# Row-tile order at every border between the six parts of a three-block transformer kernel

## The edit

The last two chunks of every part that ends in the residual sum go through a new `border`: row tile 0 of both chunks, then row tile 1 of both, with the steps of the norm set between them. The first up unit of each feed-forward part is computed by rows (`first_unit`), copied out by ScalarE, and turned by eight transposes into banks 4 and 5 (`up_copy`, `up_turn`). In a feed-forward part chunks 0 to 6 still go down behind up units 2 to 8, none goes down behind unit 9, and chunks 7 to 10 go down after the last up unit (10), the last two of them in the border. The chain of the last head group is started fewer steps after its unit, and the third mixer's key turn (`sc5`) three steps later.

```diff
@@ plan
-            if i > 1:
-                out.append((down, layer, [2 * i - 4, 2 * i - 3], r(0, D)))
+            for d in range(7, 11) if i == 12 else range(i - 2, i - 1) if 1 < i < 9 else ():
+                out.append((down, layer, [2 * d, 2 * d + 1], r(0, D)))
...
-PREP = 1
-WAITS = ((4, 1), (6, 1))
...
@@ Schedule.first_unit
-        for si, tt in ((0, 0), (1, 0), (0, 1), (1, 1)):
+        self.add("tok", u, 0, 0, 0)
+        self.add("tok", u, 0, 0, 1)
+        self.add("tok", u, 1, 0, 0)
+        self.second_tile(m, 0)
+        self.add("tok", u, 1, 0, 1)
+        self.second_tile(m, 2)
+        for si in range(2):
             for half in range(2):
-                self.add("tok", u, si, tt, half)
-                if tt == 1 and half == 1:
+                self.add("tok", u, si, 1, half)
+                if half == 1:
                     self.split(ns[si] + RING)
-                if tt == 1:
-                    self.pump()
-            if tt == 0:
-                self.second_tile(m, 2 * si)
+                self.pump()
         return u
+    def prepare(self):
+        if self.late:
+            self.hurry()
+    def border(self, ka, ca, kb, cb, ready=lambda: None):
+        m = self.norms
+        self.norms += 1
+        more = m < 6
+        na = self.next_slot()
+        self.crossed.add(na)
+        self.ends.append(na)
+        def quarter(n, tt, hf):
+            self.add("wide", n, tt, hf, *((ka, self.at[ca]) if n == na else (kb, self.at[cb])), False, n != na, "x")
+        for hf in range(2):
+            quarter(na, 0, hf)
+            self.pump()
+        ready()
+        nb = self.next_slot()
+        for hf in range(2):
+            quarter(nb, 0, hf)
+            self.pump(hf == 0)
+            self.add("residual", m, 0, hf)
+            if more:
+                self.add("square", m, 0, hf)
+        if more:
+            self.add("root", m, 0)
+            self.add("scale", m, 0, 0)
+            self.add("scale", m, 0, 1)
+        quarter(na, 1, 0)
+        quarter(na, 1, 1)
+        self.split(na + RING)
+        self.prepare()
+        quarter(nb, 1, 0)
+        self.add("residual", m, 1, 0)
+        if more:
+            for ci in range(4):
+                self.add("high", m, 0, ci)
+                if ci < 2:
+                    self.add("low", m, 0, ci)
+                if ci == 1:
+                    self.add("square", m, 1, 0)
+        quarter(nb, 1, 1)
+        self.split(nb + RING)
+        self.add("residual", m, 1, 1)
+        if more:
+            self.add("square", m, 1, 1)
+            self.add("low", m, 0, 2)
+            self.add("low", m, 0, 3)
+            self.add("root", m, 1)
+            self.prepare()
+            self.add("scale", m, 1, 0)
+            self.add("scale", m, 1, 1)
+    def summed(self, m, q):
+        return 4 * self.ends[m - 1] + (3, 4, 7, 8)[q]
...
@@ Schedule.wide
     def wide(self, kbase, chunk, first, last, emptied):
         n = self.next_slot()
-        if last and emptied == "x":
-            self.ends.append(n)
         for tt in range(2):
             for hf in range(2):
                 self.add("wide", n, tt, hf, kbase, chunk, first, last, emptied)
                 if tt == 1 and hf == 1:
                     self.split(n + RING)
-                self.pump(not last or 2 * tt + hf < PREP)
+                self.pump(not last or not tt + hf)
@@ Schedule.mixer
     def mixer(self, a, m, between=lambda: None):
         ng, nT = a.ng, a.nT
-        self.norm(between, True)
+        if m == 0:
+            self.norm(between, True)
         turned, vals, units = [], [0, 0], qk_units(ng)
         pair, q = [0], [0]
@@ -423,7 +483,8 @@
             def go():
                 self.add("qk_sum", a, n)
                 yield
-                yield
+                if hg < 3:
+                    yield
                 self.add("qk_rope", a, n, u, early)
...
                     end = i == 3 and j == len(units) - 1
-                    heads(u, p, q[0], i, WAITS[ng == 3][end], end)
+                    heads(u, p, q[0], i, 1 if end else 3 if i == 3 else 6 if ng == 3 else 4, end)
                     q[0] += 1
-        for i in range(4):
+        for i in range(2):
             self.until((a.name, i))
-            self.wide(2 * i, self.at[a.name, i], i == 0, i == 3, "x")
+            self.wide(2 * i, self.at[a.name, i], i == 0, False, "x")
+        self.until((a.name, 2))
+        self.border(4, (a.name, 2), 6, (a.name, 3), lambda: self.until((a.name, 3)))
         self.drain()
     def ffn(self, f, m):
-        self.norm()
-
         def rows(i):
             for part in range(5 if f.conv else 4):
                 self.add(("up0", "up1", "up2", "up3", "up4")[part if f.conv or not part else part + 1], f, i)
@@ -485,22 +546,36 @@
                     self.over.add((f.name, i))
                 yield
-        for i in range(13):
-            if i < 11:
-                f.units[i] = self.unit(m, (4 + 2 * (i % 2), 5 + 2 * (i % 2)), True)
-                f.chunks[i] = self.chunk((f.name, i))
-                g = rows(i)
-                next(g)
-                self.hiq.append(g)
-            if i > 1:
-                d = i - 2
-                self.until((f.name, d))
-                self.wide((2 * d) % 8, f.chunks[d], d == 0, d == 10, "x")
-                f.freed[d] = self.slot
+        def turned_rows():
+            self.add("up_copy", f, 1)
+            yield
+            self.add("up_turn", f)
+            yield from rows(0)
+        f.units[0] = self.first_unit(m, (0, 1))
+        self.add("up_copy", f, 0)
+        f.chunks[0] = self.chunk((f.name, 0))
+        self.hiq.append(turned_rows())
+        def down(d):
+            self.until((f.name, d))
+            self.wide((2 * d) % 8, f.chunks[d], d == 0, False, "x")
+            f.freed[d] = self.slot
+        for i in range(1, 11):
+            f.units[i] = self.unit(m, (4 + 2 * (i % 2), 5 + 2 * (i % 2)), True)
+            f.chunks[i] = self.chunk((f.name, i))
+            g = rows(i)
+            next(g)
+            self.hiq.append(g)
+            if 1 < i < 9:
+                down(i - 2)
+        down(7)
+        down(8)
+        self.until((f.name, 9))
+        self.border(2, (f.name, 9), 4, (f.name, 10), lambda: self.until((f.name, 10)))
     def third(self, c, m):
@@ Schedule.third
-        self.norm(split=True)
...
             self.add("sc4", c)
-            yield
-            yield
+            for _ in range(5):
+                yield
             self.add("sc5", c, self.pt("kT"))
...
-        ks = [self.chunk(("m", j)) for j in range(4)]
+        ks = [self.chunk(("merged", j)) for j in range(4)]
         for j in range(2):
             self.add("m_turn", c, j, self.pt(("m", j)), ks[j])
-        for i in range(4):
-            self.wide(2 * i, ks[i], i == 0, i == 3, "x")
+        for i in range(2):
+            self.wide(2 * i, ks[i], i == 0, False, "x")
             if i == 0:
                 for j in range(2, 4):
                     self.add("m_turn", c, j, self.pt(("m", j)), ks[j])
+        self.border(4, ("merged", 2), 6, ("merged", 3))
...
+def up_sums(K, f, i):
+    if i == 0:
+        return K.bank[4:6], (K.S["turned"], f.m // 2 + 1)
+    return [K.bank[b] for b in K.sched.units[f.units[i]][1]], (K.S["slot"], unit_end(K, f.units[i]))
...
@@ scalar_program
+    def up_copy(f, tt):
+        W.wait_ge(S["slot"], 4 * sched.units[f.units[0]][0] + 4 * tt + 4)
+        s.activation(f.rows[:, tt, :], K.bank[tt], ACT.Copy).then_inc(S["rows"], 1)
...
@@ vector_program, residual
-            W.wait_ge(S["slot"], 4 * sched.ends[m - 1] + 2 * tt + hf + 1)
+            W.wait_ge(S["slot"], sched.summed(m, 2 * tt + hf))
...
@@ tensor_program
+    def up_copy(f, tt):
+        read[tt] = [(S["rows"], 2 * (f.m // 2) + tt + 1)]
+    def up_turn(f):
+        W.wait_ge(S["rows"], 2 * (f.m // 2) + 2)
+        claim(4, 5)
+        for n in range(4):
+            for tt in range(2):
+                o = (n % 2) * SEQ + tt * P
+                t = pe.transpose(K.bank[4 + n // 2][:, o:o + P], f.rows[:, tt, n * P:n * P + P], K.ident)
+        t.then_inc(S["turned"], 1)
```

More of the change, by code:

```diff
@@ L879, in ffn_views @@
     f.name, f.m, f.conv, f.cw = name, m, cw is not None, cw
+    f.rows = by2(K.arena[:, 2048:3072])
     f.Y = [K.arena[:, 1024 * i:1024 * i + 1024].rearrange("p (n t) -> p n t", n=4) for i in range(2)]
@@ L898, in build @@
                                    "hi", "lo", "slot", "pt", "rot", "nt", "xnew", "sqd", "root", "pow", "scaled", "xh", "xl", "hh", "hl",
-                                   "cv", "tapped", "fsilu", "fmul", "v_own")}
+                                   "cv", "tapped", "fsilu", "fmul", "v_own", "rows", "turned")}
         K.x = sb("x", [P, 2, D])
@@ L931, in build @@
         s.ffn(FC, 5)
-        for tt in range(2):
-            for hf in range(2):
-                s.add("residual", 6, tt, hf)
         assert s.slot == len(slots), (s.slot, len(slots))
@@ L1215, in turned_high @@
```

(25 more changed lines are left out.)

## What the kernel has to compute

```python
def conv_ffn(h, w_up, conv_w, conv_b, w_down):
    S = h.shape[1]
    u = h @ w_up
    up = jnp.pad(u, ((0, 0), (CONV_WIDTH - 1, 0), (0, 0)))
    uc = conv_b + sum(conv_w[j] * up[:, j:j + S] for j in range(CONV_WIDTH))
    gate, val = uc[..., :D_FF], uc[..., D_FF:]
    return (jax.nn.silu(gate) * val) @ w_down
...
    for i in range(DEPTH):
        hn = rmsnorm(x, attn_norm[i])
        if i % 2 == 0:
            j = i // 2
            x = x + mixer_dilated(hn, a_w_qkv[j], a_q_norm[j], a_k_norm[j], a_w_o[j], cos, sin)
        else:
            j = i // 2
            x = x + mixer_moba(hn, b_w_qkv[j], b_q_norm[j], b_k_norm[j], b_w_o[j], cos, sin)
        hn = rmsnorm(x, ffn_norm[i])
        x = x + conv_ffn(hn, ffn_w_up[i], ffn_conv_w[i], ffn_conv_b[i], ffn_w_down[i])
...
        merged = gates[:, :, 0] * (y_dn @ w_branch_dn[l]) + gates[:, :, 1] * (y_swa @ w_branch_swa[l])
        x = x + merged @ w_out[l]
        h2 = rms_norm(x, ffn_norm[l])
        x = x + (jax.nn.silu(h2 @ w_gate[l]) * (h2 @ w_up[l])) @ w_down[l]
```

## Where the time went without the edit

| what | value |
|---|---|
| median of three runs | 1345.03 us (1342.12 to 1345.22) |
| profiled execution's own time | 1346.43 us |
| span of the profiled execution | 1344.6 us |
| TensorE (PE) busy | 1281.0 us, 95% |
| VectorE (DVE) busy | 836.2 us, 62% |
| ScalarE (ACT) busy | 668.0 us, 50% |
| GpSimd (POOL) busy | 172.1 us, 13% |
| mean granted TensorE clock | 0.978 |

### One profiled run, no edit

The page is one execution under the profiler, slowest core; times in us unless marked ns, Lnnn a source line. Parts: engine busy times, 40 slices in busy tenths (PEclk is TensorE's granted clock), DMA queues, the critical chain, the costliest instruction groups (busy, mean ns, idle before and its releaser), DMA issues.

```text
span 1344.6 us, 19439 instructions
## 1 busy us (share of the span) xinstructions
PE 1281.0 (95%) x7834; PEld 1119.9 (83%) x7834; DVE 836.2 (62%) x1432; ACT 668.0 (50%) x1086; POOL 172.1 (13%) x228
## 2 busy tenths in 40 slices
PE   6999999999899999998989999998988999999998
PEld 5878788787699999876769999977877977899997
DVE  5476646755477666765556666685787556654443
ACT  5444544444355555555555555565763333544442
POOL 0062204421000000042100000011026000000000
PEclk9999999999699999999989999999998999999999
DMA  6542325322035545453224555455241124355551
GB/s 256 215 161 90 126 95 184 119 104 95 31 133 214 186 184 184 152 189 117 94 100 168 203 188 188 158 184 205 96 155 64 64 94 179 139 184 188 188 188 63
DMA packets 27977, 199.20 MB, mean 148 GB/s; under 512 B 3104, under 2 KB 3120, under 8 KB 4592
## 3 DMA queue, kind: packets, MB, share of 16 engines
q1 hardware_dynamic: 26928, 192.98, 40.0%
q0 software_dynamic: 816, 4.68, 1.0%
q10 hardware_dynamic: 144, 0.30, 0.1%
HBM read 195.33 MB, written 2.62 MB: 147 GB/s over the span
## 4 chain that ended last, share of the span: by engine, by line
PE 83%; DVE 7%; ACT 5%; POOL 2%; issue 1%; DMA 1%; POOLq 0%; DVEq 0%; ACTq 0%
PE ps L1883 29%; PE ps L1865 22%; PE ps L1898 18%; PE ps L1972 3%; PE ps L1931 3%; PE ps L2073 2%; DVE wl L1392 2%; PE ps L1958 2%; ACT wh L1145 2%; POOL small L1003 1%; PE ps L1918 1%; PE ps L1845 1%; DVE arena L1650 1%; POOL arena L1029 1%; ACT arena L1153 1%
## 5 line engine op out<-in xcount | busy, mean ns | idle before, releaser
L1145 ACT ACTIVATE wh<-raw 128x1024 fp32r<-128x1024 f32 (+1 forms) x366 | 374.2, 1050 | 307.7 <-PE ps L1883 186.6
L1392 DVE TENSOR_TENSOR wl<-raw,wh 128x1024 fp32r<-128x1024 f32 (+1 forms) x366 | 439.6, 1227 | 94.0 <-ACT wh L1145 94.0
L1003 POOL TENSOR_TENSOR small<-small,keep 128x16 f32<-128x16 f32 (+2 forms) x36 | 72.3, 2008 | 908.8 <-DVE small L1405 529.2
L1883 PE MATMUL ps<-XH,wh 128*128 128x256 f32 x1152 | 188.6, 286 | 0.0
L1883 PE MATMUL ps<-XL,wh 128*128 128x256 f32 x1152 | 186.9, 285 | 0.0
L1883 PE MATMUL ps<-XH,wl 128*128 128x256 f32 x1152 | 186.0, 284 | 0.0
L1883 PEld LDWEIGHTS ps<-XH,wh 128*128 128x128 f32 x1152 | 162.3, 194 | 3.9 <-issue 1.8
L1883 PEld LDWEIGHTS ps<-XL,wh 128*128 128x128 f32 x1152 | 160.8, 194 | 0.2 <-DVE XL L1420 0.2
L1883 PEld LDWEIGHTS ps<-XH,wl 128*128 128x128 f32 x1152 | 159.9, 193 | 0.0
L1865 PE MATMUL ps<-wh,XL 128*128 128x512 f32 (+1 forms) x496 | 148.1, 402 | 0.3 <-DVE XL L1420 0.3
L1865 PE MATMUL ps<-wh,XH 128*128 128x512 f32 (+1 forms) x496 | 142.0, 409 | 3.6 <-ACT wh L1145 3.5
(11 more groups left out here) (204 smaller groups left out, 1327.5 us busy)
## 6 DMA issues: line engine op xcount, KB each, us to landing
raw<-in_w SPq DMA_DIRECT2D x181, 1024.0 KB, 4.9
scr<-arena POOLq DMA_DIRECT2D x1, 1536.0 KB, 8.8
raw<-in_w SPq DMA_DIRECT2D x2, 528.0 KB, 3.6
x<-in_x SPq DMA_DIRECT2D x2, 512.0 KB, 4.8
arena<-scr POOLq DMA_DIRECT2D x1, 1024.0 KB, 7.2
out<-x SPq DMA_DIRECT2D x2, 512.0 KB, 2.6
arena<-in_c POOLq DMA_DIRECT2D x1, 908.0 KB, 5.0
arena<-in_a POOLq DMA_DIRECT2D x1, 800.0 KB, 5.0
```

The source lines that it names most:

```text
L1003: return g.tensor_tensor(v, v, K.kt["mhalf"][:, 0:n], ALU.pow)
L1145: s.activation(K.wh[n % RING][:, o], K.raw[n % RAW][:, o], ACT.Copy).then_inc(S["hi"], 1)
L1392: v.tensor_tensor(K.wl[n % RING][:, o], K.raw[n % RAW][:, o], K.wh[n % RING][:, o].bitcast(F32), ALU.subtract).then_inc(S["lo"], 1)
L1883: e = pe.matmul(o, wt[:, j, cols], xa[:, 4 * si + j, :], start=i == 0 and si == 0 and nt % 2 == 0, stop=i == 11 and si == 1, skip_group_ch ...
```

## On the chip

The kernel needs nearly the same time, 0.34% more.

The changed kernel takes 1351.69 us, the median of 20 runs (1341.53 to 1362.51); the kernel before takes 1345.70 us in 20 runs beside it (1342.12 to 1348.10). The ratio is 1.0034 with a 95% interval of 1.0020 to 1.0049, so the change makes the kernel a little slower. It leaves out the two longest runs, which were taken as disturbed.

What follows compares the result with a forecast made beforehand. TensorE was taken to bound the kernel, busy 1281.0 of 1344.6 us, leaving only idle time to win. Gains of 12.7 us (borders, key turn) less 5 us of costs gave about 8 us: 1337 us, range 1331 to 1345.

Steps and rivals of the forecast that it cites:

- the earlier chain gives back part of the lost cover: Tail of the last head group: two covering quarters come after it, the earlier chain returns part, 1 us lost.
- the sign of the chain: Tail of the last head group: the earlier chain was counted as a gain against the lost cover, net 1 us lost.
- the strongest way to the other side: Mixer tails uncovered by two quarters stretch several us at low clock, border waits move to copies and turns: 1352 us; slower 0.09.
- three waits into the feed-forward parts: Three borders into feed-forward parts: about 3 us each waiting for the norm, now hidden, so 9 us won.
- the row form and the turn: First up units: row form saves 0.6 us, eight added transposes cost at most 1.3; some 2 us lost for three.
- new waits: ScalarE and VectorE share the norm, the splits and the copies: 2 us left for waits.
- The two borders into mixers: Borders into mixers, which already start on tile 0: 1 us won at each.
- The later key turn: Third mixer: turning the keys later should remove a TensorE wait of 1.7 us.
- tail term: Tail of the last head group: 1 us lost, counted within the 5 us set against the gains.

## Looking back

### Why the prediction was wrong

**What the change did.** The changed kernel is 0.34% slower (ratio 1.0034, interval 1.0020 to 1.0049), and the main cause is what it does to the tails of the two attention mixers. In such a tail the chain of the last head group runs: its queries and keys are rotated by position (the rope, on VectorE and GpSimd), turned by TensorE, and go through scores and value products, with quarters of the output product set between the steps as cover. The change starts this chain fewer steps after its unit and moves two covering quarters behind the tail. With these two things put back in both mixers and all else kept, the kernel took 1338.71 us, ratio 0.9949 (0.9932 to 0.9965). So the rest of the change wins about 6.9 us, and the two tail edits together cost about 0.85%, 11.4 us. With only the cover put back the ratio was 1.0028, with only the chain put back 0.9993: the earlier chain alone costs 0.79%, 10.6 us, and the lost cover alone 0.44%, 5.9 us.

**The step that failed.** The prediction said that in the tail the earlier chain gives back part of the lost cover, so that 1 us is lost. The size was off by ten times, and the sign of the chain was wrong. The steps of a chain are counted in pieces of TensorE's work; fewer steps between a unit and its turn mean less work to hide the chain behind. In the first mixer the rope was ready 9.5 us after the unit's last matmul, and 11.5 us with the chain put back; but TensorE was at the turn after 5.7 us and not 9.4, so it waited 3.94 us for the rope and not 2.13. In the kernel before with the earlier chain alone, TensorE's waits for the rope rose from 3.9 to 9.3 us, and the kernel took 1359.60 us, ratio 1.0098 (1.0081 to 1.0116). The prediction had read that in the kernel before TensorE waits between the small matmuls of the tail, and took the tail's end for the thing to bring forward; it did not look for what the chain waits on at its start, where that kernel already waited 0.5 and 1.4 us for the rope in its two mixers.

**Why the tail is dear.** Behind the last covering quarter only small matmuls are left, with waits on other engines between them. In the profiled executions they ran alone for 24.7 us in the first mixer before the change, and for 33.6 us after it. The granted clock was at its lower level, 1.2 GHz, in both: 0.52 from 340 to 360 us before, 0.50 from 340 to 370 us after. So the low clock is not new, it lasts longer. Ahead of its fall TensorE had gone through small matmuls with waits of 0.58 to 0.74 us between them; at the lower level 12 of them took 2.79 us and not 1.45. A first dip, to 0.50 from 314 to 322 us, followed the wait of 3.94 us for the rope and passed. In the second mixer TensorE was busy 131.3 us instead of 123.9 with about as many matmuls, at a mean clock of 0.92 instead of 0.98; there the dips lie in several places and not only in the tail.

The Trainium skill, "TensorE: Matmul & The Clock Gate", section "A second HAM failure mode: psum-queue depth-cycling", tells of a bf16 kernel in which TensorE idles briefly and often between groups of matmuls, so that the clock swings between its two levels. The traces here agree in that the idle spells were as short as 0.58 us; but the clock did not swing in this tail, it stayed at 0.50 for 30 us.

That the clock is a cause and not only a sign was tested by adding 48 matmuls of 512 columns, whose sums nobody uses, ahead of the waits of these two tails, about 11 us of TensorE. The clock from 334 to 358 us was then 1.00, and in the profiled executions, which run alike up to the added work, the tail ended 8 us earlier with more work in it (the changed kernel's is 6.5 us longer than its median). Over all runs a gain is not clear: the medians are 1345.53 and 1351.69 us, but the ratios 1.0012 (0.9993 to 1.0030) and 1.0034 (1.0020 to 1.0049) overlap. The work added is not free either: in executions at the same mean clock of 0.982 the kernel with it took 1352.28 and 1352.65 us, the changed kernel 1343.76 to 1346.12. One more of its twelve took 1353.92 us at 0.981; its other executions, at 0.985 to 0.991, took 1343.27 to 1348.21 us. The spread of the changed kernel goes the same way: 1341.53 us in a run with a mean granted clock of 0.983 and 1360.28 us in one with 0.970.

The prediction named uncovered quarters and the low clock as the strongest way to the other side, at 1352 us, and gave slower 9 in 100. That its 1352 us lies on the measured 1351.69 is in part luck: it blamed the two quarters and border waits that move to the new copies and turns, but the larger part was the earlier chain, which it had on the other side of the sum, and the border waits did not come.

**What was right.** The borders. Their three waits into the feed-forward parts were priced at 9 us, the row form and the turn at 2 us lost for three, and new waits at 2 us. The three feed-forward parts with their borders measure 3.45, 3.99 and 3.14 us shorter, 10.6 us together. At the first border 5.6 us lay between the last down and the first up product, 2.85 of them idle; now the one follows the other at once. The eight added transposes hold up the next matmul by 0.79 us, under the 1.3 us allowed, and the 2 us left for waits are met by five waits of 0.4 us on weight splits in the three parts. What the prediction did not count is that the sixteen transposes of the norm, which took 2.7 us of the first border before, hold TensorE up by 1.5 us now that they stand between other matmuls. The down products moved behind the last up unit are part of these stretches too, and were not measured by themselves. The two borders into mixers, priced at 1 us each, had waits of 0.7 and 0.8 us before and have none and 1.0 us now.

**What was priced and is not there.** The later key turn (the transposes of the third mixer's keys), put at 1.7 us. With the key turn put back, the kernel with both tails put back took 1337.73 us, ratio 0.9938 (0.9923 to 0.9954), no worse than with the later one (0.9949). What is won ahead of it in the third mixer is given back some 20 us later, where VectorE waits for the bias mask that went out to memory and back: 5.9 us of wait on TensorE in the changed kernel, 8.2 us in the kernel with both tails put back, 0.9 us before. With the lines of the bias started three steps earlier that kernel took 1331.22 us, ratio 0.9900 (0.9886 to 0.9915); the same edit in the kernel before brought nothing, 1.0006 (0.9993 to 1.0019). Part of this wait is that the round trip itself got longer: out and back took 16.0 us in the profiled execution of the kernel before, 19.2 in the changed one, 21.3 with both tails put back, and 15.9 once the lines started earlier; why is not shown. The prediction took a wait on TensorE as time to be had without asking what the next wait would be. So the 6.9 us of the kernel with both tails put back, near the 8.7 us that the sum gives without its tail term, are two misses that partly cancel: more won in the feed-forward parts, and nothing in the third mixer.

**What stays open.** The two tail edits do not add: the earlier chain alone costs 0.79%, the lost cover alone 0.44%, both together only 0.85%. That the clock joins them, since either alone leaves TensorE idle enough for it to fall, is argued and not shown. Why the earlier chain alone costs 13 us in the kernel before is not shown either: its profiled execution was the fastest of six, 7.5 us longer than the profiled one of the kernel before, and 5.4 us of that are waits for the rope.

**A better version.** With both tails put back, two attention steps between quarters so that the same cover reaches further into the tail, and the bias lines earlier, the kernel took 1323.51 us, ratio 0.9844 (0.9819 to 0.9868).

### What to carry to other kernels

Before moving independent work away from a chain, count what it hides there: in this kernel the matmuls that cover a chain on other engines were worth more at the chain's end than at a border, and bringing the chain forward without bringing its inputs forward only moved the wait. Spread scarce cover thinly over the whole chain instead of spending it at the front; here the same 12 quarters, with two attention steps between two of them instead of one, won 0.6%. And before pricing a removed wait at its length, look for the transfer or chain that will end next behind it.

### What the runs showed of the hardware

The granted clock stayed at its lower level in a stretch where TensorE was busy most of the time: 25.52 of 30.00 us, with no single wait above 0.8 us between 340 and 370 us. Matmuls of no use, put ahead of the waits there, held the clock at 1.00 (334 to 358 us), and their 11 us or so of work did not make the kernel measurably slower (ratio 1.0012 against 1.0034). One and the same program spread over 19 us (1341.53 to 1360.28) on one core, in step with its mean granted clock (0.983 down to 0.970). The mask's way out to memory, 1.5 MB, took 8.8 us in the profiled execution of the kernel before, 10.7 to 12.1 in the six profiled kernels that have the later key turn and start it at the old step, 6.1 with the key turn put back, and 7.6 to 8.6 in the four that start it three steps earlier; that it meets the weight stream at another moment is likely, but was not tested.
